# Experts' U and V rows in one gather of 8 KB rows, a ring of nine buffers, and weights worked out per four slots

## Chip, cores and metric

The kernel runs on one NeuronCore of a Trainium2 chip. The metric is device time in microseconds (us) of one execution. Engine names follow the profile: PE is TensorE (PEld its weight loads), DVE is VectorE, ACT is ScalarE, POOL is GpSimd, SP is SyncE; a "q" behind a name is the engine's queue of DMA issues.

## What is computed

One inference step of a two-layer diffusion backbone over 640 tokens (five tiles of 128; tile 0 holds prompt tokens, tiles 1 to 4 latent tokens), width 1024, all in float32. Layer 0 mixes tokens by windowed attention and a state-space scan, layer 1 by a gated recurrence. After the mixer each layer has a channel mixer of single-neuron experts, which is the part that the change touches:

```python
q = (x @ P['p_w_q'][l]).reshape(m, PEER_HEADS, 2, PEER_DKEY)
s = jnp.einsum('mhpd,hpnd->mhpn', q, P['p_sub_keys'][l])
top_s, top_i = lax.top_k(s, PEER_TOPK)                  # 8 heads, 2 x 128 keys, top 16 of each
cand_s = top_s[:, :, 0, :, None] + top_s[:, :, 1, None, :]
best_s, best_pos = lax.top_k(cand_s, PEER_TOPK)         # 16 of the 256 sums
gate = jax.nn.softmax(best_s, axis=-1)
act = gelu(einsum('pd,phkd->phk', x, u[expert])) * gate # u, v: 16384 rows of 1024 per layer
out = einsum('phk,phkd->pd', act, v[expert])
```

Each token picks 8 x 16 = 128 experts in each layer, and each expert is one row of U and one row of V, 4 KB each.

## The kernel before

The function project_and_peer holds one layer's output projection and its expert stage. Its work is written out by hand for each engine: every engine runs its own program in order, and semaphores order the engines against each other. A slot is one expert for each of a tile's 128 tokens (one per partition); a head has 16 slots, a tile 8 heads, a layer 5 tiles, hence 40 heads (STEPS, index g; t is the tile and i the head in it) and 640 slots.

Per slot, GpSimd issues two indirect gathers: the U rows into a ring of 8 buffers (L455) and, one head later, the V rows into a second ring of 8 (L463). VectorE multiplies U with the normed token (h2p, kept in PSUM) and sums: the dot (L555, in head). When a head's 16 dots are there, head works out softmax and the gelu with ScalarE's two exponentials (L558 to L571; L670 and L672 on ScalarE). ScalarE then turns each weight into a 128x128 diagonal matrix (L686, ring of 4), and TensorE multiplies that diagonal with the slot's V rows into an accumulator in PSUM (L785: the combine, four matmul records per slot). A U buffer is free after its dot (ufree), a V buffer after its combine (vfree).

Top-k for head g+2 (topk, L494 to L520) runs on VectorE as one block ahead of the dots of head g. The router's scores for the next tile (score, L724; four blocks of 16 matmul records) go over TensorE in two blocks of two, in the heads i = 4 and 5; ScalarE copies them to S, which has two buffers (L631). normed makes the next tile's token (L484, L485, in head 3), added puts the last tile's sum into x (L527, L540, in head 2).

At a layer's start TensorE does mix (transposes, layer 0 only), the output projection (project, L700: two halves for each of five tiles), the turn of the first token tile (L710) and the first scores. score(0,0) comes after project(1,1). VectorE runs projected(0), normed(0), projected(1), topk(0), topk(1) and then starts with head 0; projected(2), (3) and (4) lie between and inside the first two heads. GpSimd's first U gather waits for topk(0), its first V gather for the last projection (the semaphore mm). At the end of a layer the last 5 slots are weighted and added by VectorE (L534, L536) instead of TensorE, then come the sum, the gate and the addition to x (L538 to L540). In layer 0 the norms for layer 1 (normed_early, turn_early) are worked into the heads of the last tile.

SP's queue loads the router's rows (router_weights: 6 MB and 2 MB, L395 and L396), the gates and the modulation rows.

Of the kernel before, what the change touches and what calls it, by code (L numbers as in the profile page):

```python
# [9 lines left out]
ALU = mybir.AluOpType  # L10
# [3 lines left out]
P = 128  # L14
D = 1024
# [9 lines left out]
RING = 8  # L25
DIAGS = 4
# [40 lines left out]
class Link:  # L67
# [5 lines left out]
    def __call__(self, ins):  # L73
        ins.then_inc(self.sem.h, 1)
        self.n = self.n + 1
        self.eng.wait_ge(self.sem.h, self.n)

# [313 lines left out]
def router_weights(m, sp, l):  # L391

    for k in range(2):
        sp.dma_start(m.bcp[:, k, :], m.mod[l * 12 + 3 + k:l * 12 + 4 + k, :].to_broadcast([P, D])).then_inc(m.sems.pbc.h, 16)
    sp.dma_start(m.wqA[:, :, :], m.wqk_rows[l][:, 0:12, :]).then_inc(m.sems.pw.h, 16)  # L395
    sp.dma_start(m.wqB[:, :, :], m.wqk_rows[l][:, 12:16, :]).then_inc(m.sems.pw.h, 16)  # L396


def project_and_peer(nc, m, l, out):
# [5 lines left out]
    u_flat, v_flat = m.p_u.rearrange("l e d -> (l e) d"), m.p_v.rearrange("l e d -> (l e) d")  # L405
    x, ps = m.x, m.ps
    STEPS = TILES * PH
    bcs = (s.bc, s.bc1)
    early = {} if out else {(TILES - 1) * PH + 1 + t: t for t in range(TILES - 1)}
    BY_PE = TOPK - 5  # L410

    def count(g):

        return BY_PE if g == STEPS - 1 else TOPK

# [3 lines left out]

    with nc.Block() as block:  # L420
        @block.sync
        def _(sp):
            router_weights(m, sp, l)
            sp.wait_ge(so.ev.h, so.ev.at(2 * TILES))
            for c in range(2):
                sp.dma_start(m.gate[:, c, :], m.mod[l * 12 + 6 * c + 5:l * 12 + 6 * c + 6, :].to_broadcast([P, D])).then_inc(s.pgt.h, 16)
            sp.wait_ge(s.phr.h, s.phr.at(1))
            for k in range(2):
                sp.dma_start(m.bcp[:, k, :], m.mod[l * 12 + 9 + k:l * 12 + 10 + k, :].to_broadcast([P, D])).then_inc(s.pbc.h, 16)
# [12 lines left out]
        @block.gpsimd  # L442
        def _(pool):
            for g in range(STEPS + 1):
                for j in range(TOPK):
                    b = j % RING
                    if g < STEPS:
                        if j == 0:
                            pool.wait_ge(s.ix.h, s.ix.at(g + 1))
                            if g == 0 and rows:  # L450
                                pool.wait_ge(so.tp.h, so.tp.at(TILES))
                        if g * TOPK + j >= RING:
                            pool.wait_ge(s.ufree.h, s.ufree.at(g * TOPK + j - RING + 1))
                        e = m.idx[:, g // PH % 2, (g % PH) * TOPK + j:(g % PH) * TOPK + j + 1]
                        nc.gpsimd.indirect_dma_start(m.ur[:, b, :], None, u_flat, bass.IndirectOffsetOnAxis(ap=e, axis=0)).then_inc(s.ud[b].h, 16)  # L455
                    if g >= 1:
                        h = g - 1
                        if h == 0 and j == 0:
                            pool.wait_ge(so.mm.h, so.mm.at(2 * TILES))
                        if h * TOPK + j >= RING:  # L460
                            pool.wait_ge(s.vfree.h, s.vfree.at(h * TOPK + j - RING + 1))
                        e = m.idx[:, h // PH % 2, (h % PH) * TOPK + j:(h % PH) * TOPK + j + 1]
                        nc.gpsimd.indirect_dma_start(m.vr[:, b, :], None, v_flat, bass.IndirectOffsetOnAxis(ap=e, axis=0)).then_inc(s.vd[b].h, 16)  # L463

        @block.vector
        def _(dve):
            ch = Link(dve, s.cv)

            def projected(t):
                for b in range(2):  # L470
# [7 lines left out]
                    q = nc.vector.tensor_tensor(xv, xv, m.oproj[:, :], ALU.add)  # L478
                    q.then_inc(s.xup.h, 1)
# [7 lines left out]
            def topk(g):  # L487
                t, i = divmod(g, PH)
                S = m.S[:, t % 2, i * 2 * P:(i + 1) * 2 * P]
                if i % 2 == 0:  # L490
                    dve.wait_ge(s.pse.h, s.pse.at(4 * t + i // 2 + 1))
                for p in range(2):
                    a = S[:, p * P:(p + 1) * P]
                    ch(nc.vector.max(m.tv[:, p, 0:8], a))  # L494
                    nc.vector.max_index(m.ti[:, p, 0:8], m.tv[:, p, 0:8], a)  # L495
                    ch(nc.vector.match_replace(m.cs2[:, p * P:(p + 1) * P], m.tv[:, p, 0:8], a, LOWEST))
                    ch(nc.vector.max(m.tv[:, p, 8:16], m.cs2[:, p * P:(p + 1) * P]))  # L497
                    ch(nc.vector.max_index(m.ti[:, p, 8:16], m.tv[:, p, 8:16], m.cs2[:, p * P:(p + 1) * P]))  # L498
                nc.vector.tensor_copy(m.tif[:, :, :], m.ti[:, :, :])
                ch(nc.vector.tensor_tensor(m.cs[:, :].rearrange("p (a b) -> p a b", a=TOPK),  # L500
                                           m.tv[:, 0, :].unsqueeze(2).to_broadcast([P, TOPK, TOPK]),
                                           m.tv[:, 1, :].unsqueeze(1).to_broadcast([P, TOPK, TOPK]), ALU.add))
                ch(nc.vector.max(m.bv[:, 0:8], m.cs[:, :]))
                nc.vector.max_index(m.bp[:, 0:8], m.bv[:, 0:8], m.cs[:, :])
                ch(nc.vector.match_replace(m.cs2[:, :], m.bv[:, 0:8], m.cs[:, :], LOWEST))
                ch(nc.vector.max(m.bv[:, 8:16], m.cs2[:, :]))
                ch(nc.vector.max_index(m.bp[:, 8:16], m.bv[:, 8:16], m.cs2[:, :]))
# [35 lines left out]
            def head(g):  # L543
# [4 lines left out]
                for j in range(TOPK):  # L548
                    b = j % RING
                    if g == 0 and j == RING:  # L550
                        projected(3)
# [1505 lines left out]
```

## Time and profile before

| What | Value |
|---|---|
| Median of 3 runs | 4847.84 us (4845.53 to 4850.51) |
| Profiled execution, span | 4844.9 us |
| TensorE busy | 3902.5 us, 81% |
| VectorE busy | 3122.0 us, 64% |
| GpSimd busy | 2751.4 us, 57% |
| ScalarE busy | 1059.2 us, 22% |
| Gathers on GpSimd's queue | 1347.38 MB, 70.6% of 16 DMA engines' span |
| Mean rate of all transfers | 311 GB/s |

The busy times count matmuls, elementwise work and, for GpSimd, the making of descriptors. They are means over stages with different limits. Waiting isn't busy. The span is from the first to the last instruction.

### The profile page before, as it was taken

The numbers are of one execution on the slowest core, as the hardware profiler recorded it, in microseconds if no ns is written. First come the engines' busy times: TensorE is split into PE (matmuls) and PEld (weight loads), VectorE is DVE, ScalarE is ACT, GpSimd is POOL, SyncE is SP. The second block draws the span as 40 slices with busy tenths as digits, with TensorE's granted clock in tenths as the row PEclk, the third lists the DMA queues.
The fourth block names the chain that finished last, engine by engine and source line by source line (L and its number), as shares of the span: only waits on it lengthen the run. The fifth ranks groups of instructions, "written<-read, shape, count | busy, mean of one in ns | idle before, by whom it ended". The sixth has DMA issues, their size and how long they took to land. (4 is left out here: it accounts for less than half of the span.)

```text
span 4844.9 us, 42012 instructions
## 1 busy us (share of the span) xinstructions
PE 3902.5 (81%) x11980; PEld 1815.1 (37%) x11980; DVE 3122.0 (64%) x8296; ACT 1059.2 (22%) x2830; POOL 2751.4 (57%) x2982
## 2 busy tenths in 40 slices
PE   6786797877977878877689997788878779778777
PEld 4445552322322323322256665433323223223222
DVE  0144767777677677777346666577777776776774
ACT  2212421111111111111145554111111111111111
POOL 0112417777777777777532232067777777777776
PEclk8887999999999999999899998899999999999999
DMA  9332549999999999999901101299999999999999
GB/s 377 124 112 91 181 167 400 390 409 406 389 409 407 389 407 394 409 397 403 345 24 49 48 25 38 115 364 397 400 402 392 409 401 394 409 403 393 409 409 367
DMA packets 462545, 1508.44 MB, mean 311 GB/s; under 512 B 52994, under 2 KB 102218, under 8 KB 459516
## 3 DMA queue, kind: packets, MB, share of 16 engines
q0 software_dynamic: 372832, 1347.38, 70.6%
q1 hardware_dynamic: 87196, 141.82, 8.5%
q10 hardware_dynamic: 2304, 16.78, 0.8%
q8 instruction: 88, 1.44, 0.1%
q14 instruction: 125, 1.02, 0.1%
HBM read 1484.84 MB, written 20.94 MB: 311 GB/s over the span
## 5 line engine op out<-in xcount | busy, mean ns | idle before, releaser
L785 PE MATMUL psall<-work 128*128 128x512 f32 x5080 | 2425.4, 608 | 655.2 <-DMA work<-in_p_v,idx 583.6
L555 DVE CUSTOM_DVE_ANT_0 work<-work,psall 128x1024 f32<-128x1024 f32 x1280 | 1517.5, 1219 | 841.5 <-DMA work<-in_p_u,idx 841.0
L785 PEld LDWEIGHTS psall<-work 128*128 128x128 f32 x5080 | 884.7, 190 | 2188.5 <-issue 1118.7
L455 POOL DMA_INDIRECT work<-in_p_u,idx x1280 | 1220.0, 953 | 746.1 <-issue 335.1
L463 POOL DMA_INDIRECT work<-in_p_v,idx x1280 | 1222.1, 955 | 489.1 <-issue 321.1
L686 ACT ACTIVATE work<-ident,work 128x128 f32<-128x128 f32 x1270 | 483.4, 399 | 1910.6 <-PE psall L785 1878.7
L1597 PE MATMUL psall<-work 128*128 128x512 f32 x640 | 283.7, 596 | 15.3 <-ACT work L1689 11.5
L724 PE MATMUL psall<-work 128*128 128x512 f32 x640 | 278.2, 592 | 0.0
L724 PEld LDWEIGHTS psall<-work 128*128 128x128 f32 x640 | 121.6, 190 | 153.1 <-issue 153.1
L1597 PEld LDWEIGHTS psall<-work 128*128 128x128 f32 x640 | 119.3, 191 | 151.5 <-issue 151.5
L1570 POOL TENSOR_SCALAR work<-work 128x256 f32<-128x256 f32 x40 | 33.8, 844 | 240.6 <-ACT work L1681 240.6
L672 ACT ACTIVATE work<-work 128x16 f32<-128x16 f32 x80 | 17.2, 216 | 632.8 <-DVE work L561 632.8
L1793 DVE TENSOR_TENSOR work<-psall,work 128x128 f32<-128x128 f32 x560 | 116.5, 288 | 50.5 <-ACT work L1708 50.5
L700 PE MATMUL psall<-work 128*128 128x512 f32 x320 | 141.9, 602 | 1.2 <-PEq L1521 1.2
L1761 DVE TENSOR_TENSOR work<-psall,ident 128x128 f32<-128x128 f32 x40 | 11.7, 292 | 164.1 <-PE psall L1650 164.1
L1579 POOL TENSOR_TENSOR work<-work 128x256 f32<-128x256 f32 x40 | 29.1, 727 | 154.0 <-ACT work L1687 154.0
L555 DVE DVE_READ_ACCUMULATOR2_ANT work<- 128x1 f32 x1280 | 105.9, 83 | 0.0
L1766 DVE COPY_PREDICATED work<-lmask,psall 128x128 f32<-128x128 uint8 x280 | 84.5, 302 | 29.2 <-DVE work L1766 0.5
L963 PE MATMUL psall<-work 128*128 128x512 f32 (+2 forms) x320 | 99.5, 472 | 0.0
L631 ACT ACTIVATE work<-psall 128x512 f32<-128x512 f32 x40 | 23.6, 596 | 318.7 <-PE psall L724 318.7
L700 PEld LDWEIGHTS psall<-work 128*128 128x128 f32 x320 | 61.5, 194 | 77.1 <-issue 76.9
L1060 POOL MEMSET work<- 64x644 f32 x1 | 0.6, 629 | 150.1 <-POOLq L930 150.1
(296 smaller groups left out, 3825.0 us busy)
## 6 DMA issues: line engine op xcount, KB each, us to landing
work<-in_w_ada SPq DMA_DIRECT2D x96, 384.0 KB, 5.3
work<-in_p_u,idx POOLq DMA_INDIRECT x1280, 8.1
work<-in_p_v,idx POOLq DMA_INDIRECT x1280, 8.1
work<-in_o_w_in SPq DMA_DIRECT2D x40, 512.0 KB, 7.3
work<-in_p_w_qT SPq DMA_DIRECT2D x32, 512.0 KB, 8.1
wqk_rows<-work ACTq DMA_DIRECT2D x16, 1024.0 KB, 7.7
work<-in_w_ada SPq DMA_DIRECT2D x16, 768.0 KB, 10.0
work<-wqk_rows SPq DMA_DIRECT2D x2, 6144.0 KB, 19.5
```

The lines of the kernel that those rows point to most:

```text
L455: nc.gpsimd.indirect_dma_start(m.ur[:, b, :], None, u_flat, bass.IndirectOffsetOnAxis(ap=e, axis=0)).then_inc(s.ud[b].h, 16)
L463: nc.gpsimd.indirect_dma_start(m.vr[:, b, :], None, v_flat, bass.IndirectOffsetOnAxis(ap=e, axis=0)).then_inc(s.vd[b].h, 16)
L555: nc.vector.tensor_tensor_reduce(m.ur[:, b, :], m.ur[:, b, :], m.h2p[:, :], 1.0, 0.0, ALU.mult, ALU.add, m.d16[:, j:j + 1]).then_inc(s.ufr ...
L686: nc.scalar.activation(m.dgb[:, j % DIAGS, :], m.ident[:, :], ACT.Copy, scale=m.wt[:, t % 2, i * TOPK + j:i * TOPK + j + 1]).then_inc(s.dg ...
L700: q = nc.tensor.matmul(ps[bank(t) + b][:, :], m.mixT[:, t, k, :], m.ew[:, b, k, :], start=(k == 0), stop=(k == KC - 1))
L724: q = nc.tensor.matmul(ps[(2 if t == 0 else 6) + n % 2][:, :], m.phT[:, k, :], w[:, :, k * P:(k + 1) * P], start=(k == 0), stop=(k == KC - 1))
L785: q = nc.tensor.matmul(o[:, k * 512:(k + 1) * 512], m.dgb[:, j % DIAGS, :], m.vr[:, b, k * 512:(k + 1) * 512], start=(i == 0 and j == 0), ...
L963: q = nc.tensor.matmul(m.ps[n % 8][:, 0:width], m.hT[:, k, c * P:(c + 1) * P], m.ew[:, p % 2, k, 0:width], start=(k == 0), stop=(k == KC - 1))
L1570: nc.gpsimd.tensor_scalar(m.alf[:, b, t, :], m.raw[:, x, 256:512], 0.0, None, ALU.min)
L1597: nc.tensor.matmul(ps[0][:, :], m.hT[:, k, t * P:(t + 1) * P], m.ow[:, b, k, 0:4, :].rearrange("p g n -> p (g n)"), start=(k == 0), stop=( ...
L1766: q = nc.vector.copy_predicated(m.So[:, t, :], m.lmask[:, l, :], ps[5 + r // 4][:, (r % 4) * P:(r % 4 + 1) * P])
L1793: q = nc.vector.tensor_tensor(out_v, in_v, ref, ALU.subtract)
```

## The change

Eight edits, all in project_and_peer and in the memory plan in build:

1. On the host U and V are laid side by side (p_uv), so that an expert is one row of 8 KB. One gather per slot brings both into one of nine buffers (m.uv, RING = 9). A buffer is free after its combine (vfree).
2. Weights are worked out per four slots (GRP = 4): three small operations behind the fourth dot, an exponential on ScalarE, three more behind the next slot's dot. The softmax moves out: ScalarE's gate_exp works on the head's best scores as soon as they are there, and VectorE's gates divides by the sum at the end of the head two before.
3. topk is a generator of some 20 steps; two steps follow each dot of head g (three in head 2, from slot 6 on). S has one buffer.
4. The score blocks are cut into their eight matmuls. For the next tile, one goes behind every second combine in the heads 3 to 6; of tile 0, scores 2 and 3 go beside the first eight combines of heads 1 and 2.
5. All five projections are ahead of the first combine on TensorE, and projected(0) to (4) ahead of the first dot on VectorE. score(0,0) goes ahead of project(1,1).
6. The router's rows come in four loads of 2 MB; the last two wait for the last two half projections. The modulation rows go ahead of the gates.
7. added moves to head 1 (slot 10), normed to head 2 (slot 4), the early norms to slot 6. Diagonals have a ring of 6.
8. VectorE takes the last 4 slots of a layer instead of the last 5.

```diff
-RING = 8
-DIAGS = 4
+RING = 9
+DIAGS = 6
+GRP = 4
...
+            for n in range(2):
+                sp.wait_ge(so.mm.h, so.mm.at(2 * TILES - 1 + n))
+                sp.dma_start(m.wqk[2 + n], m.wqk_rows[l][:, 8 + 4 * n:12 + 4 * n, :]).then_inc(s.pw[2 + n].h, 16)
...
+            for n in range(N):
+                g, j = divmod(n, TOPK)
+                if j == 0:
+                    pool.wait_ge(s.ix.h, s.ix.at(g + 1))
...
+                if n == RING - 1:
+                    pool.wait_ge(so.mm.h, so.mm.at(2 * last))
+                if n >= RING:
+                    pool.wait_ge(s.vfree.h, s.vfree.at(n - RING + 1))
...
+                nc.gpsimd.indirect_dma_start(m.uv[n % RING], None, uv_flat, bass.IndirectOffsetOnAxis(ap=e, axis=0)).then_inc(s.ud[n % RING].h, 16)
...
+            def gates(g):
+                dve.wait_ge(s.gx.h, s.gx.at(g + 1))
+                ch(nc.vector.reciprocal(m.sr[:, :], m.sm[:, g % 2, :]))
+                ch(nc.vector.tensor_tensor(m.gt[:, g % 4, :], m.ge[:, g % 2, :], m.sr[:, :].to_broadcast([P, TOPK]), ALU.mult))
...
+            def before_exp(q):
...
+                dve.wait_ge(s.ufree.h, s.ufree.at(GRP * (q + 1)))
+                ch(nc.vector.scalar_tensor_tensor(out=e, in0=d, scalar=0.044715, in1=d, op0=ALU.mult, op1=ALU.mult))
+                ch(nc.vector.scalar_tensor_tensor(out=e, in0=e, scalar=1.0, in1=d, op0=ALU.add, op1=ALU.mult))
+                nc.vector.tensor_scalar(e, e, -50.0, None, ALU.max).then_inc(s.smx.h, 1)
+                return ch.mark(nc.vector.tensor_tensor(d, d, m.gt[:, g % 4, j:j + GRP], ALU.mult))
+
+            def after_exp(q, k):
...
+                dve.wait_ge(s.sme.h, s.sme.at(q + 1))
+                ch(nc.vector.tensor_scalar(e, e, 1.0, None, ALU.add))
+                ch(nc.vector.reciprocal(e, e))
+                nc.vector.tensor_tensor(m.w32[:, c], d, e, ALU.mult).then_inc(s.wr.h, 1)
...
+                ahead = topk(g + 2) if g + 2 < STEPS else ()
+                for j in range(TOPK):
+                    n = g * TOPK + j
+                    dot(n)
+                    if n % GRP == 0 and n:
+                        after_exp(n // GRP - 1, open_group)
+                    if n % GRP == GRP - 1:
+                        open_group = before_exp(n // GRP)
+                    if g != 2 or j >= 6:
+                        for _ in zip(range(3 if g == 2 else 2), ahead):
+                            pass
+                    if i == 1 and j == 10 and t >= 1:
+                        added(t - 1)
+                    if i == 2 and j == 4 and t < last:
+                        normed(t + 1)
+                    if early and t == last and 2 <= i < 2 + last and j == 6:
+                        normed_early(i - 2)
+                for _ in ahead:
+                    pass
+                if g + 2 < STEPS:
+                    gates(g + 2)
...
+                combine(n)
+                if g in (1, 2) and j < KC:
+                    score_piece(0, g + 1, j)
+                if 3 <= i < 7 and t < last and j % 2 == 0:
+                    score_piece(t + 1, i - 3, j // 2)
```

A program for ScalarE follows from these: per group of four one exponential, then four diagonals, each of which waits for the combine six slots before; between groups the copies of scores, the statistics and gate_exp.

## Rows read from the trace of the kernel before

**Rows 1.** Windows of the expert stage (us; busy time, instructions; clock, DMA share, GB/s).

```profile
core 0: us, PE busy (x) PEld busy (x) DVE busy (x) ACT busy (x) POOL busy (x), PEclk, DMA share, GB/s
1340.00:1440.00 100.00, 75.73 (x157) 26.33 (x156) 69.33 (x173) 14.94 (x42) 74.14 (x80) 1.00 1.03 409
1250.00:1300.00 50.00, 48.56 (x113) 21.11 (x112) 33.99 (x87) 9.09 (x25) 35.89 (x38) 1.00 0.96 370
```

**Rows 2.** Page, costliest groups: ScalarE's diagonals and its copies of scores.

```profile
L686 ACT ACTIVATE work<-ident,work 128x128 f32<-128x128 f32 x1270 | 483.4, 399 | 1910.6 <-PE psall L785 1878.7
L631 ACT ACTIVATE work<-psall 128x512 f32<-128x512 f32 x40 | 23.6, 596 | 318.7 <-PE psall L724 318.7
```

**Rows 3.** DMA view: packets, two queues (packets, MB), and the key loads.

```profile
DMA packets 462545, 1508.44 MB, mean 311 GB/s; under 512 B 52994, under 2 KB 102218, under 8 KB 459516
q8 instruction: 88, 1.44, 0.1%
q14 instruction: 125, 1.02, 0.1%
...
work<-in_p_keysT POOLq DMA_DIRECT2D x2, 1024.0 KB, 13.0
```

**Rows 4.** Windows: set-up loads of 6 KB rows; layer 1's long router rows.

```profile
30.00:40.00 10.00, 6.36 (x21) 0.40 (x24) 2.73 (x4) 0.00 (x0) 1.51 (x3) 0.50 1.02 415
3088.00:3092.00 4.00, 4.00 (x10) 1.71 (x9) 0.00 (x0) 0.00 (x0) 0.00 (x0) 1.00 1.00 424
```

**Rows 5.** GpSimd in order of time: both layers' first gathers, two in steady state.

```profile
680.35 1.03 POOL L455 DMA_INDIRECT work<-in_p_u,idx  x1 [135.76 <-DVE idx L520]
...
1399.68 0.94 POOL L463 DMA_INDIRECT work<-in_p_v,idx  x1 [0.30 <-issue]
1400.92 0.94 POOL L455 DMA_INDIRECT work<-in_p_u,idx  x1 [0.30 <-issue]
...
3131.43 1.04 POOL L455 DMA_INDIRECT work<-in_p_u,idx  x1 [135.47 <-DVE idx L520]
```

**Rows 6.** Issue to landing: the U gather issued at 680.35, that at 689.22.

```profile
DMA to landing us min/median/max: 4.3/4.3/4.3
...
DMA to landing us min/median/max: 6.1/6.1/6.1
```

**Rows 7.** TensorE and VectorE in order of time at layer 0's start.

```profile
662.83 7.03 PE L724 MATMUL psall<-work 128*128 128x512 f32 x16
...
670.57 27.63 PE L700 MATMUL psall<-work 128*128 128x512 f32 x64
...
670.53 0.29 DVE L494 MAX8 work<-work 128x8 f32<-128x128 f32 x1 [6.08 <-ACT work L631]
```

**Rows 8.** VectorE in order of time: last dot of a head, small operations, top-k.

```profile
1399.19 1.22 DVE L555 CUSTOM_DVE_ANT_0 work<-work,psall 128x1024 f32<-128x1024 f32 x1 [1.33 <-DMA work<-in_p_u,idx]
...
1400.45 0.17 DVE L558 TENSOR_TENSOR work<-work 128x16 f32<-128x16 f32 x1
...
1402.32 0.18 DVE L571 TENSOR_TENSOR work<-work 128x16 f32<-128x16 f32 x1
...
1412.13 0.17 DVE L520 TENSOR_SCALAR idx<-work 128x16 uint32<-128x16 f32 x1
```

**Rows 9.** TensorE and VectorE in order of time at the layers' ends.

```profile
2370.12 19.15 PE L785 MATMUL psall<-work 128*128 128x512 f32 x44 [0.45 <-ACT work L686]
...
2383.00 0.75 DVE L534 TENSOR_SCALAR work<-work 128x1024 f32<-128x1024 f32 x1 [13.36 <-DMA work<-in_p_v,idx]
...
2389.68 1.28 DVE L536 SCALAR_TENSOR_TENSOR work<-work 128x1024 f32<-128x1024 f32 x1 [0.91 <-DMA work<-in_p_v,idx]
...
2393.51 1.23 DVE L540 TENSOR_TENSOR x<-x,work 128x1024 f32<-128x1024 f32 x1
...
4840.63 1.22 DVE L540 TENSOR_TENSOR x<-x,work 128x1024 f32<-128x1024 f32 x1
```

More of the change, by code:

```diff
@@ L76, in __call__, with mark, until @@
         self.eng.wait_ge(self.sem.h, self.n)
+    def mark(self, ins):
+        ins.then_inc(self.sem.h, 1)
+        self.n = self.n + 1
+        return self.n
+    def until(self, n):
+        self.eng.wait_ge(self.sem.h, n)
     def close(self):
@@ L404, in project_and_peer, with landed, col @@
     rows = m.rows
-    u_flat, v_flat = m.p_u.rearrange("l e d -> (l e) d"), m.p_v.rearrange("l e d -> (l e) d")
+    uv_flat = m.p_uv.rearrange("l e d -> (l e) d")
     x, ps = m.x, m.ps
     STEPS = TILES * PH
+    N = STEPS * TOPK
+    GROUPS_N = N // GRP
+    BY_PE = N - GRP
     bcs = (s.bc, s.bc1)
[L409 to L414, printed above, removed]
+    early = not out
+    last = TILES - 1
     def bank(t):
         return 6 if t % 2 == 0 else 0
+    def landed(n):
+        return s.ud[n % RING].at(16 * (n // RING + 1))
+    def col(n):
+        return n % (2 * TOPK)
     with nc.Block() as block:
@@ new lines, in added @@
+                    for n in range(BY_PE, N):
+                        v, w = m.uv[n % RING][:, D:], m.w32[:, col(n):col(n) + 1]
+                        if n == BY_PE:
+                            dve.wait_ge(s.wr.h, s.wr.at(GROUPS_N))
+                            ch(nc.vector.tensor_scalar(m.ph[:, :], v, w, None, ALU.mult))
+                        else:
+                            ch(nc.vector.scalar_tensor_tensor(out=m.ph[:, :], in0=v, scalar=w, in1=m.ph[:, :], op0=ALU.mult, op1=ALU.add))
@@ L586, in _ @@
             projected(1)
-            topk(0)
-            topk(1)
+            for _ in topk(0):
+                pass
+            projected(2)
+            for _ in topk(1):
+                pass
+            projected(3)
+            projected(4)
+            for g in range(2):
+                gates(g)
             dve.wait_ge(s.pht.h, s.pht.at(1))
@@ L741, in turn_early, with combine @@
                 q.then_inc(s.tp.h, 1)
+            def combine(n):
+                o, b = m.acc[n // SLOTS % 2], n % RING
+                pe.wait_ge(s.dg.h, s.dg.at(n + 1))
+                pe.wait_ge(s.ud[b].h, landed(n))
+                for k in range(2):
+                    q = nc.tensor.matmul(o[:, k * 512:(k + 1) * 512], m.dgb[:, n % DIAGS, :], m.uv[b][:, D + k * 512:D + (k + 1) * 512],
+                                         start=(n % SLOTS == 0), stop=(n % SLOTS == SLOTS - 1 or n == BY_PE - 1), skip_group_check=True)
+                q.then_inc(s.vfree.h, 1)
             mix(0)
@@ new lines, in _ @@
+            pe.wait_ge(so.ev.h, so.ev.at(2 * TILES - 2))
+            for n in range(BY_PE):
+                g, j = divmod(n, TOPK)
+                t, i = divmod(g, PH)
+                if j == 0 and i == 0 and t == 1:
+                    pe.wait_ge(s.pse.h, s.pse.at(4))
+                if j == 0 and i == 0 and t >= 2:
+                    pe.wait_ge(s.accfree.h, s.accfree.at(t - 1))
+                combine(n)
[3 more added lines that the diff above has]
+                    score_piece(t + 1, i - 3, j // 2)
+                if i == 2 and j == 12 and t < last:
+                    turn(t + 1)
+                if early and t == last and 2 <= i < 2 + last and j == 14:
+                    turn_early(i - 2)
@@ L808, in project_and_peer @@
     s.pse.base += 4 * TILES
-    s.pw.base += 32
+    for q in s.pw:
+        q.base += 16
     s.pbc.base += 64
```

397 lines of the change are left out of this document (184 added, 213 removed).

## The prediction, made blind

> **What bounds the kernel now.** I read the stretches (what each engine and the DMA engines do) first, then the page's packet counts, then the order in time of GpSimd, TensorE and VectorE, and the landing times last. In an undisturbed stretch of the expert stage the DMA engines show a busy share of 1.03 and move 409 GB/s, while VectorE and TensorE are busy for 69 and 76 of 100 us [rows 1]: transfers set the pace there, 2.56 us for the megabyte that one slot (one expert for each of 128 tokens) needs in U and V. In a stretch where a burst of router scores goes over TensorE the rate falls to 370 [rows 1]: the V ring is then not freed in time. Two layers of 640 slots at 2.56 us would take 3277 us. Measured from the first gather to the end of the stage's last addition they take 1714.4 us (680.35 to 2394.74) and 1710.4 us (3131.43 to 4841.85) [rows 5, 9]. So some 148 us of the two stages are not transfer at full rate: start, score bursts and end. The change touches the rate and all three.
>
> **Part 1, rows of 8 KB.** Does a gathered 8 KB row travel as one packet? The page counts 462545 packets, 459516 of them under 8 KB [rows 3], which leaves 3029. That is exactly 16 stores of two router rows (2048 rows of 8 KB), two layers' two loads of long rows (512), the two key loads issued by GpSimd (256 rows of 8 KB) and queues q8 and q14 (88 and 125) [rows 3]. So 8 KB rows, GpSimd's among them, go whole. The rate: half a megabyte in 4 KB rows takes 1.282 us at 409 GB/s [rows 1]; three quarters in 6 KB rows ran at 415 in the set-up [rows 4], which is 1.895 us. The same step again gives 2.508 us for a megabyte in 8 KB rows, 418 GB/s. I take 2.51 us per slot. Ends: 2.56 (no gain) and 2.473, the 424 GB/s of the longest rows [rows 4].
>
> The Trainium skill ("DMA: Bandwidth & Descriptors", section Bandwidth, "Why small descriptors are slow") gives some 3 fixed cycles per packet on top of one per 32 bytes. By that 131 cycles per 4 KB become 129.5, a gain of 1.2% where the rows extrapolate to 2%, and the sum below would come to some 4800 us. No run here separates the two.
>
> **Part 2, one issue per slot.** GpSimd now issues a gather every 1.24 us (1399.68, 1400.92) [rows 5], 2.49 us for U and V: nearly as slow as the transfer, so that it can't catch up after a dip. After, one issue of 128 rows per slot should cost the same 1.24 of 2.51 us, off the path. If descriptors cost per byte it would be 2.49 and still be covered.
>
> **Part 3, the start.** Each half projection or score takes 6.9 us on TensorE (four in 27.63) [rows 7]. score(0,0) moves ahead of project(1,1), but the first top-k stays behind projected(1) on VectorE, whose second half (TensorE: 662.83 less 6.9 [rows 7], 1.3 for ScalarE's two copies of the turned token, two blocks of 6.9: 671.1; VectorE: two ops of 0.7) now ends at 672.6. Today top-k starts at 670.53 [rows 7] and the first gather follows 9.8 us later [rows 5]; so it comes at 682.4, 2.1 us later than now. Eight gathers of 1 MB follow at once, the ninth after project(3,1) at 699.8; they have landed at 708. But no slot is consumed until all projections are through (TensorE until 713.5, VectorE until 717), and top-k for head 2, whose first step stands behind the first dot, waits for score(0,1): 720.4 and a copy of 0.6 by ScalarE [rows 2], 721.2. From there each slot costs 1.26 for the dot (1399.19 to 1400.45) and two of some 20 top-k steps of 9.7 us in all (1402.50 to 1412.2) [rows 8], 2.23 us. The first four weights are ready at 731.6, the first combine ends at 734, and the tenth slot lands at 739.5. That is ten slots in 57 us, with the queue empty for 29 us of it; 56 in layer 1, which has no fifth mix. The moved loads (router rows 8 to 15, 4 MB) fall into that gap and cost nothing; without the gap they would cost 10 us per layer. SP's modulation rows now go ahead of the gates, and both arrive in the gap too.
>
> **Part 4, does a ring of nine feed the transfers?** A buffer is now held from the issue until its combine. Let a group's last slot land at T, with the others 2.51 apart before it. VectorE: dot 1.26, three small ops at 0.21 (ten of them in 2.05 [rows 8]), two top-k steps 0.97, the next slot's dot 1.26, three small ops: weights at T+5.0. ScalarE makes the first diagonal in 0.40 [rows 2]; TensorE needs 1.74 us per slot when fed (44 records, 11 slots, in 19.15 [rows 9]). So the group's first buffer is free at T+7.5. Its next content, six slots after T, must land at T+15.06 to leave no gap. A half-megabyte gather lands 4.3 us after its issue into an empty queue and 6.1 us behind others [rows 6]; for a megabyte that means 5.6 to 7.3, and I take 6.3, since about two others are in flight. T+13.9: 1.15 us to spare (1.8 to 0.1). The later three buffers have more.
>
> What eats that reserve: in the ten slots with top-k steps VectorE needs 2.23 and 0.35 of small ops, 2.58 us against 2.51, so it trails by up to 0.75. Over a head of 16 slots it needs 16 x 1.26 + 9.7 + 28 x 0.21 + 0.5 = 36.3 of 40.2 us: not the bound. A 128x1024 op takes 1.2 us (1.28 fused) [rows 9]. Hence, per layer, time lost in the transfer queue: five copies of h2 (1.2+0.3-1.15, 0.4 each), four times added (2.5+0.75-0.5-1.15, 1.65 each), four times normed (2.5+0.4+0.35-1.15, 2.1 each), and 4 us in heads 1 and 2, where TensorE carries a score piece beside each of eight slots (2.6 against 2.51) and VectorE three top-k steps per slot: 21 us. Layer 0 has four early norms at 1.7 on top: 28. With 0.1 us to spare it is 63 us more in all, with 1.8 some 21 less.
>
> The spread score pieces: in four heads of a tile 0.86 us goes behind every second combine; four slots then cost TensorE 4 x 1.74 + 1.72 = 8.7 of 10.0 us, hidden. If TensorE fell behind, a burst like the one at 370 GB/s would be back.
>
> New waits: at a head's end VectorE waits for ScalarE's exponential of the gates two heads on, with the next dot queued behind it; ScalarE issues it one group, 10 us, earlier. The second half of a group's weights waits for ScalarE's exponential, 0.2 us of work that starts a whole dot earlier. ScalarE's copy of a score waits for the top-k of the previous tile's same heads, done two heads before. I cost these at nothing; if ScalarE ran late by more than the reserve, each would count as in (c).
>
> **Part 5, the end.** Today the last V lands just before 2389.68 and the chain behind it takes 5.1 us, to 2394.74 [rows 9]. After, the last landing is followed by dot 1.3, three ops and an exponential 0.9, three ops 0.7, a multiple (0.75) and three fused ones (1.3 each), addition, gate and addition (1.25 each): 11.6 us. TensorE's part is done some 9 us earlier.
>
> **The sum.** Layer 0: 57 + 630 x 2.51 + 28 + 11.6 = 1677.9, and 2.1 of later start, against 1714.4: 34.4 us less. Layer 1: 56 + 1581.3 + 21 + 11.6 + 2.1 = 1672.0 against 1710.4: 38.4 less. The profiled execution's 4844.9 becomes 4772.1. It lies 2.9 us below the median of the runs, 4847.84, so I predict 4775.
>
> **Rivals.** (a) The rate does not rise, or rises by less: the 6 KB rows may have run better because SP issued them, not for their length. At 2.56 us 1260 slots cost 63 us more: 4838; half-way, some 4806. Against it stands only that the rate grows with the row in all three rows of [rows 1, 4]. The Trainium skill's rule of part 1 would land near the half-way case. It would also be the outcome if the 8 KB rows were cut up on the way, so that the change didn't do what it says; [rows 3] speak against that. Chance 0.16, half of it for each price.
> (b) The reserve of 1.15 us is nearly gone (landing 7.3 us after the issue), yet the loop still closes: 63 us, again 4838. Chance 0.10.
> (c) Slower: the ring loop itself becomes the bound. From a group's last landing to that of the second group behind it my steps give 7.5 + 0.1 + 6.3 + 2 x 2.51 = 18.9 us, where eight slots of transfer take 20.1. If semaphore hops and landing add 1.8 us to this chain, each of 160 such loops takes 0.6 to 0.7 us more, about 110, and the disturbances are no longer cushioned (30 times 1.1): 4920. It turns slower than now from some 1.4 us. For it: before, U and V had 16 buffers of half the size, U freed at the dot; now nine buffers wait for groups of four. Against it: each step has a row. Chance 0.11.
> (d) Better: 424 GB/s (47 us) and the longer reserve (21): down to 4707. Chance 0.08.
>
> **How the numbers follow.** The forecast holds 0.55, from about 4728 to 4800. Range 4705 to 4840: it takes in (d), most of (a) and (b), and leaves out (c) and the joint bad end of rate and reserve. About 0.2%, some 10 us, is what a measurement of this kernel tells from no change. Faster: forecast, (d) and most of (a) and (b), 0.82; same 0.07, from the ends of (a) and (b); slower 0.11, (c).
>
> **What would show it.** Stretches between the tiles' ends at 416 to 420 GB/s, with the same share of about 1.03, confirm part 1; 409 confirms (a). GpSimd's instructions at 0.94 us confirm part 2. A first gather near 682, then nine landings, an empty queue and the tenth landing near 740 confirm part 3. A rate below 415 in heads without added, normed or copies, with GpSimd waiting for TensorE's combine and the queue running dry in each group, says (b) or (c). An end chain near 12 us confirms part 5. I'm wrong at the root if VectorE shows no idle time in the ten top-k slots and trails over whole heads: then its 36.3 us were too few.

## The result, and the profile after

The changed kernel takes 4874.24 us (median, 4870.16 to 4881.81), the kernel before 4849.18 beside it: a ratio of 1.0055, interval 1.0041 to 1.0069. It is half a per cent slower, where 4775 was forecast. Its profiled execution has a span of 4868.4 us, 96.3 more than the forecast's 4772.1.

First the stretches; columns as in [rows 1]: busy time and count of each engine, then granted clock, share of the DMA engines, GB/s. The changed kernel:

```profile
860.00:950.00 90.00, 79.78 (x181) 33.46 (x180) 71.27 (x220) 14.91 (x51) 33.72 (x37) 1.00 1.01 417
1380.00:1460.00 80.00, 64.47 (x123) 26.99 (x124) 61.19 (x184) 13.66 (x47) 27.96 (x30) 0.84 0.96 377
...
2080.00:2330.00 250.00, 189.91 (x402) 80.58 (x401) 185.62 (x545) 45.92 (x151) 90.36 (x93) 0.87 0.97 384
...
4500.00:4780.00 280.00, 209.92 (x412) 86.16 (x411) 205.03 (x623) 40.62 (x144) 96.90 (x104) 0.88 0.98 392
```

and the kernel before in the same stretches:

```profile
860.00:950.00 90.00, 79.36 (x177) 32.10 (x177) 64.29 (x172) 12.83 (x35) 65.12 (x68) 1.00 1.01 398
1380.00:1460.00 80.00, 60.59 (x126) 21.00 (x125) 58.49 (x155) 12.43 (x35) 58.90 (x62) 1.00 1.03 409
...
2080.00:2330.00 250.00, 190.53 (x416) 70.72 (x414) 181.21 (x435) 46.57 (x127) 182.53 (x192) 0.99 1.01 400
...
4500.00:4780.00 280.00, 211.54 (x434) 73.16 (x432) 193.30 (x482) 43.30 (x122) 208.80 (x220) 1.00 1.03 409
```

The first stretch lies in heads in which TensorE also computes pieces of the next tile's scores. There the change does what was forecast: 417 GB/s at the full clock, against 398 before (the 398 holds a dip for the blocks of scores; [rows 1] has 409 for an undisturbed stretch). The other three lie in heads without pieces, and there it moves 377 to 392 GB/s where the kernel before had 400 to 409. The column that differs is TensorE's granted clock: 0.84 to 0.88 in place of 0.99 to 1.00. In the last two stretches TensorE's busy time is nearly the same, but it holds fewer matmuls (402 against 416, 412 against 434): each is slower.

Why is the clock lower? TensorE in order of time, in a head without pieces (start, duration, count, idle time before). Before:

```profile
1403.14 1.96 PE L785 MATMUL psall<-work 128*128 128x512 f32 x4 [0.60 <-DMA work<-in_p_v,idx]
1405.70 1.96 PE L785 MATMUL psall<-work 128*128 128x512 f32 x4 [0.60 <-DMA work<-in_p_v,idx]
```

After:

```profile
1423.30 17.07 PE L834 MATMUL psall<-work 128*128 128x512 f32 x32 [5.46 <-ACT work L726]
1444.93 9.63 PE L834 MATMUL psall<-work 128*128 128x512 f32 x16 [4.56 <-ACT work L726]
1455.23 7.13 PE L834 MATMUL psall<-work 128*128 128x512 f32 x16 [0.68 <-ACT work L726]
1466.76 8.83 PE L834 MATMUL psall<-work 128*128 128x512 f32 x16 [4.39 <-ACT work L726]
```

Before, the weights of a whole head lay ready, and a combine (four records) followed each landing of V, with 0.6 us between. After, four combines (16 records) come in one burst when the group's weights are there (the first line holds two groups without a pause between), and TensorE then mostly waits 4.4 to 5.5 us for the next group. A burst after the short wait of 0.68 takes 7.13 us, close to four times the 1.74 of [rows 9]; after the long ones 8.83 and 9.63. The stretches inside the first of these bursts:

```profile
1418.00:1423.00 5.00, 0.00 (x0) 0.00 (x0) 3.88 (x14) 0.36 (x2) 0.94 (x1) 0.97 1.01 423
1423.30:1427.00 3.70, 3.70 (x5) 1.63 (x6) 3.10 (x9) 0.82 (x3) 0.00 (x0) 0.50 1.01 421
1427.00:1430.00 3.00, 3.00 (x6) 1.21 (x5) 2.48 (x11) 0.00 (x0) 0.94 (x1) 0.58 0.84 289
1430.00:1434.00 4.00, 4.00 (x11) 1.80 (x10) 3.83 (x15) 1.49 (x5) 2.10 (x3) 1.00 0.98 365
```

After the idle stretch the burst runs at a granted clock of 0.50, the lower of the two levels (1.2 and 2.4 GHz); in the stretch from 1430 it is at 1.00 again. The DMA engines still move 421 GB/s when it starts; 4 us later they are at 289, since no new gather was issued. GpSimd shows that:

```profile
1418.11 0.94 POOL L474 DMA_INDIRECT work<-in_p_uv,idx  x1 [0.78 <-PE psall L834]
1427.35 0.94 POOL L474 DMA_INDIRECT work<-in_p_uv,idx  x1 [8.31 <-PE psall L834]
1430.34 0.94 POOL L474 DMA_INDIRECT work<-in_p_uv,idx  x1 [2.05 <-PE psall L834]
1432.06 0.94 POOL L474 DMA_INDIRECT work<-in_p_uv,idx  x1 [0.78 <-PE psall L834]
```

A buffer comes free when TensorE has combined it: the first 4.05 us after the burst began (1427.35 less 1423.30), the second 2.99 later, the third 1.72. The 1.72 is the forecast's 1.74; the first two are the same work with the clock at 0.50 and 0.58.

Start and end went nearly as forecast. GpSimd's first and tenth gather of layer 0, which answer to [rows 5], and VectorE's last dot and last addition, which answer to [rows 9]:

```profile
679.48 1.03 POOL L474 DMA_INDIRECT work<-in_p_uv,idx  x1 [138.08 <-DVE idx L563]
...
731.31 0.94 POOL L474 DMA_INDIRECT work<-in_p_uv,idx  x1 [33.29 <-PE psall L834]
```

```profile
2395.48 1.22 DVE L573 CUSTOM_DVE_ANT_0 work<-work,psall 128x1024 f32<-128x1024 f32 x1 [1.24 <-DMA work<-in_p_uv,idx]
...
2405.56 1.22 DVE L613 TENSOR_TENSOR x<-x,work 128x1024 f32<-128x1024 f32 x1
```

The tenth gather is issued 51.8 us after the first (679.48, 731.31), where 51.6 was worked out (682.4, 734); the last addition ends 11.3 us after the last dot begins (2395.48, 2406.78), where 11.6 was. From the tenth issue to the last dot, 630 slots, layer 0 takes 1664.2 us (forecast 1614.8) and layer 1 1659.0 (1607.8): 49.4 and 51.2 more. That is the whole miss (100.6 against 96.3, as the first gather came 2.9 us earlier than forecast), and it lies in the ring loop.

### The profile page after: what moved, and what is told of

Same layout as the page of the kernel before. It is cut to its first block and busy times, and to the rows that moved or that the text cites. A ratio compares the mean times of both kernels' runs of the same rounds, so it can differ in the third digit from the quotient of the medians.

```text
span 4868.4 us, 43296 instructions
## 1 busy us (share of the span) xinstructions
PE 3917.8 (80%) x11988; PEld 1938.2 (40%) x11988; DVE 3262.0 (67%) x9814; ACT 1045.4 (21%) x3152; POOL 1523.2 (31%) x1702
## 5 line engine op out<-in xcount | busy, mean ns | idle before, releaser
L834 PE MATMUL psall<-work 128*128 128x512 f32 x5088 | 2489.6, 637 | 650.6 <-ACT work L726 626.2
L573 DVE CUSTOM_DVE_ANT_0 work<-work,psall 128x1024 f32<-128x1024 f32 x1280 | 1558.7, 1218 | 715.0 <-DMA work<-in_p_uv,idx 709.3
L474 POOL DMA_INDIRECT work<-in_p_uv,idx x1280 | 1214.1, 949 | 2472.9 <-PE psall L834 2139.7
L834 PEld LDWEIGHTS psall<-work 128*128 128x128 f32 x5088 | 1007.5, 203 | 2069.0 <-issue 1198.8
L726 ACT ACTIVATE work<-ident,work 128x128 f32<-128x128 f32 x1272 | 406.4, 390 | 726.9 <-DVE work L594 725.4
L719 ACT ACTIVATE work<-work 128x4 f32<-128x4 f32 x320 | 66.1, 207 | 2026.1 <-DVE work L582 2026.1
L801 PE MATMUL psall<-work 128*128 128x512 f32 x640 | 325.1, 597 | 2.5 <-ACT work L684 1.3
L1679 PE MATMUL psall<-work 128*128 128x512 f32 x640 | 283.0, 595 | 15.5 <-ACT work L1771 11.8
L801 PEld LDWEIGHTS psall<-work 128*128 128x128 f32 x640 | 123.9, 194 | 160.4 <-issue 156.8
L1679 PEld LDWEIGHTS psall<-work 128*128 128x128 f32 x640 | 119.1, 191 | 151.3 <-issue 151.3
L771 PE MATMUL psall<-work 128*128 128x512 f32 x320 | 141.4, 603 | 1.2 <-PEq L1603 1.2
L1843 DVE TENSOR_TENSOR work<-psall,ident 128x128 f32<-128x128 f32 x40 | 11.6, 291 | 161.9 <-PE psall L1732 161.9
L771 PEld LDWEIGHTS psall<-work 128*128 128x128 f32 x320 | 61.7, 194 | 78.0 <-issue 78.0
L1681 PEld LDWEIGHTS psall<-work 128*128 128x128 f32 x640 | 77.8, 192 | 19.1 <-issue 19.1
L184 PE MATMUL psall<-work 128*128 128x128 f32 x512 | 65.1, 286 | 16.1 <-DMA work<-in_p_w_qT 15.9
L486 DVE TENSOR_TENSOR work<-psall,gate 128x512 f32<-128x512 f32 x20 | 13.8, 691 | 95.7 <-PE psall L771 95.7
```

Of the source, the lines that this page charges most:

```text
L474: nc.gpsimd.indirect_dma_start(m.uv[n % RING], None, uv_flat, bass.IndirectOffsetOnAxis(ap=e, axis=0)).then_inc(s.ud[n % RING].h, 16)
L573: nc.vector.tensor_tensor_reduce(u, u, m.h2p[:, :], 1.0, 0.0, ALU.mult, ALU.add, m.d32[:, col(n):col(n) + 1]).then_inc(s.ufree.h, 1)
L719: nc.scalar.activation(m.e32[:, c], m.e32[:, c], ACT.Exp, scale=-2.0 * GELU_C).then_inc(s.sme.h, 1)
L726: nc.scalar.activation(m.dgb[:, n % DIAGS, :], m.ident[:, :], ACT.Copy, scale=m.w32[:, col(n):col(n) + 1]).then_inc(s.dg.h, 1)
L771: q = nc.tensor.matmul(ps[bank(t) + b][:, :], m.mixT[:, t, k, :], m.ew[:, b, k, :], start=(k == 0), stop=(k == KC - 1))
L801: q = nc.tensor.matmul(ps[(2 if t == 0 else 6) + n % 2][:, :], m.phT[:, k, :], m.wqk[n][:, :, k * P:(k + 1) * P], start=(k == 0), stop=(k ...
```

## Experiments

The theory (A): pauses between bursts lower TensorE's clock, the cold bursts free the buffers late, and the ring loop has no reserve for that. Rivals: the loop is too long even at the full clock (B); or rate, GpSimd or VectorE's order hold the heads without pieces (C).

**Filling the pauses.**

```diff
+            def fill(t, i, j):
+                if j % GRP != GRP - 1 or (3 <= i < 7 and t < last) or (t == 0 and i in (1, 2) and j < KC):
+                    return
...
+                for _ in range(2):
+                    nc.tensor.matmul(ps[6][:, 0:512], m.ident[:, :], m.gate[:, 1, 0:512], start=True, stop=True)
...
                 combine(n)
+                fill(t, i, j)
```

So behind every fourth combine of the heads without pieces stand two matmuls whose result is not used. (The lines left out of fill skip the last group of a few heads, and wait until the bank of PSUM that the fill writes, and the modulation row that it reads, are there.)

> The changed kernel, with two matmuls of 512 columns on constant data put on TensorE behind every fourth combine in the heads that carry no score pieces (heads 0, 1, 2 and 7 of a tile, all heads of the last tile); their result is not used. Theory A (TensorE's clock): in those heads TensorE pauses 3 to 5 us between groups of four, is granted 0.5 of its clock afterwards, and the first two combines of the group take 4.0 and 3.0 us instead of 1.95 and 1.72; this makes the ring loop longer than eight transfers. With the pause filled the granted clock stays at 0.97 or more throughout, the stretches without pieces move 408 to 418 GB/s instead of 377 to 400, and the time falls from 4874 to 4790 to 4815 us. Theory B (nine buffers are too few for groups of four at any clock): more work on TensorE changes nothing or costs a little, 4870 to 4890. Theory C (the transfers themselves are slower in those heads): 4870 to 4880.

Measured: 4804.21 us, ratio 0.9911 (0.9892 to 0.9930). The stretches in this run:

```profile
1380.00:1460.00 80.00, 70.77 (x160) 29.75 (x160) 65.34 (x197) 13.82 (x49) 30.88 (x32) 1.00 1.01 411
...
4500.00:4780.00 280.00, 246.18 (x551) 103.51 (x550) 204.84 (x606) 43.11 (x152) 105.72 (x110) 0.99 1.01 414
```

TensorE in order of time (L851 is the fill):

```profile
1420.19 7.13 PE L834 MATMUL psall<-work 128*128 128x512 f32 x16 [1.28 <-ACT work L726]
1427.16 1.88 PE L851 MATMUL psall<-gate,ident 128*128 128x512 f32 x4
1430.06 7.13 PE L834 MATMUL psall<-work 128*128 128x512 f32 x16 [1.02 <-ACT work L726]
```

Work whose result nobody uses makes the kernel 70 us faster: pauses are 1.0 to 1.3 us, each burst takes 7.13, and the rate is 411 to 414. (A) holds; (B) and (C) would have left the time where it was. It does not hold for all of the miss: 4804 is still 29 us above the forecast's 4775.

**Pauses alone, in the kernel before.** Rows, buffers, weights and order as before; TensorE only waits for four V landings before the first of four combines.

```diff
-                    pe.wait_ge(s.vd[b].h, ...)
+                    if j % 4 == 0:
+                        for w in range(j, min(j + 4, count(g))):
+                            pe.wait_ge(s.vd[w % RING].h, ...)
```

> The kernel before, with one wait added: TensorE begins the combines of a group of four slots only when the fourth V has landed, so that its pauses go from 0.6 us per slot to some 3 us per four slots. Rows, buffers, weights and order stay as before. If pauses lower the granted clock: in 1340 to 1440 it falls from 1.00 to 0.85 to 0.92, bursts of four combines take 8 to 10 us in place of 7.1, and the time rises to 4860 to 5000 (V's buffers are also held longer). If the clock fell for another reason that came with the change (long rows, one transfer for U and V, VectorE's order): it stays at 0.98 to 1.00 here, and the time at 4845 to 4900 by the longer hold alone.

Measured: 4969.43 us, ratio 1.0254 (1.0229 to 1.0279). Two stretches:

```profile
860.00:950.00 90.00, 73.93 (x159) 31.10 (x158) 57.02 (x151) 12.63 (x34) 58.31 (x62) 0.94 0.92 360
...
1340.00:1440.00 100.00, 78.30 (x154) 32.18 (x155) 77.23 (x217) 16.11 (x43) 74.89 (x79) 0.90 1.03 409
```

TensorE in order of time:

```profile
1392.27 7.10 PE L787 MATMUL psall<-work 128*128 128x512 f32 x16 [1.43 <-DMA work<-in_p_v,idx]
1402.51 8.80 PE L787 MATMUL psall<-work 128*128 128x512 f32 x16 [3.14 <-DMA work<-in_p_v,idx]
1412.75 7.10 PE L787 MATMUL psall<-work 128*128 128x512 f32 x16 [1.44 <-DMA work<-in_p_v,idx]
1422.99 8.80 PE L787 MATMUL psall<-work 128*128 128x512 f32 x16 [3.14 <-DMA work<-in_p_v,idx]
```

Of the change only the grouping of the combines is in this kernel, and the clock of [rows 1]'s stretch falls from 1.00 to 0.90. In these lines bursts behind pauses of 3.1 us take 8.80, those behind 1.4 us 7.10: a cold burst ends later, shortens the next pause, and so the two alternate. The rate in that stretch stays at 409: the buffers there have the reserve for a burst that is 1.7 us longer. Most of the time is lost in the heads with scores (360 against 398 in the stretch from 860), where V's buffers are now held longer; no run separates the longer hold from the lower clock there. So in this kernel a lower clock cost nothing where the loop had reserve.

**Weights per two slots**, which undoes one part of the change.

```diff
-GRP = 4
+GRP = 2
```

(ScalarE's side work keeps its place, as twice as many groups go by.)

> The changed kernel with weights per two slots in place of four, without any fill; the last two slots of a layer go over VectorE instead of four, so that the end is some 2.6 us shorter per layer. If pauses of TensorE between groups lower the granted clock, halved groups halve the pauses (3.5 of 5 us busy) and the clock in heads without pieces goes from 0.84 to 0.9 back to 0.97 and more; GpSimd's wait for the combine falls. VectorE then has 56 in place of 28 small ops of 0.21 us per head, 36.3 plus 5.9, 42.2 us for 16 slots, against 40.2 of transfer: it becomes the bound, 2 us per head, and the time is 4850 to 4950 at a high clock. If the clock has nothing to do with the pauses, it stays near 0.87 in those heads and VectorE's ops come on top: over 4950. If VectorE's ops hide better than my sum says: 4790 to 4850, clock high.

Measured: 4786.40 us, ratio 0.9876 (0.9861 to 0.9891), the lowest median of all. TensorE in order of time:

```profile
1415.17 3.70 PE L834 MATMUL psall<-work 128*128 128x512 f32 x8 [1.18 <-ACT work L726]
1420.23 3.70 PE L834 MATMUL psall<-work 128*128 128x512 f32 x8 [1.36 <-ACT work L726]
1426.03 3.70 PE L834 MATMUL psall<-work 128*128 128x512 f32 x8 [2.09 <-ACT work L726]
```

One stretch without pieces:

```profile
1690.00:1800.00 110.00, 77.96 (x165) 30.58 (x164) 98.64 (x345) 20.84 (x71) 39.83 (x42) 0.97 1.00 408
```

Two lines of the page (the dots, and the gathers' issues):

```profile
L573 DVE CUSTOM_DVE_ANT_0 work<-work,psall 128x1024 f32<-128x1024 f32 x1280 | 1557.4, 1217 | 310.4 <-DMA work<-in_p_uv,idx 305.8
...
work<-in_p_uv,idx POOLq DMA_INDIRECT x1280, 13.0
```

Pauses of 1.2 to 2.1 us, a clock of 0.97, 408 GB/s. My sum for VectorE was too high: it is busy for 98.6 of 110 us, 36.1 per head, not 42.2, and still waits 306 us for landings; a dependent small op takes 0.16 to 0.20, and several run beside the top-k steps that follow. The last line (issue to landing, median) is 8.6 us in the changed kernel: now gathers are issued 4.4 us earlier and wait in the queue, so groups of two give the loop reserve as well as clock.

Which of the two counts? The same with the earlier start (below) and one fill matmul behind each pair:

> As the kernel with groups of two and the earlier dots, and one fill matmul (0.86 us) behind every second combine of the heads without score pieces (3.44 + 0.86 of 5.0 us). If the granted clock of 0.95 to 0.98 that is left in those heads with groups of two still costs time: the clock goes to 1.00, their rate from 405 to 411 up to 412 to 417 GB/s, and the time to 4758 to 4770. If VectorE's blocks of 2.5 us (added, normed, the copy) are what is left: the same as without the fill, within 4 us. If the fill is in the way of the next pair: 5 to 30 us more than without.

Measured: 4802.36 us (4787.81 without the fill). Its clock is 1.00 in 1340 to 1440 against 0.93 without, the rate 409 against 408: with reserve in the loop the rest of the clock is worth nothing. The 14.6 us are lost at the start of each layer, where the first fill matmul, and the combines behind it, wait for the modulation row that the fill reads:

```profile
730.58 2.04 PE L852 MATMUL psall<-gate,ident 128*128 128x512 f32 x2 [9.89 <-DMA gate<-mod_rows]
```

In layer 1 this wait is 8.70 us. From the 65th gather to the last dot the layers take 1489.8 and 1492.8 us with this fill, 1493.3 and 1492.1 without: there it neither costs nor gains.

**More fill.** Four matmuls in place of two.

> The same fill with four matmuls instead of two behind every fourth combine of the heads without score pieces, so that TensorE there is as full as beside the pieces (8.7 of 10 us). If what is left of the low clock with two (0.94 to 0.97 in some stretches, 390 to 405 GB/s there) still costs time, the clock rises to 0.98 and more, those stretches to 410 and more, and the time falls to 4788 to 4800. If what is left is the ring loop itself (the blocks of added, normed and copies that VectorE puts between groups), the clock rises but the time stays at 4800 to 4808. If the fill is by now in the way of the next group's combines, it goes up: 4808 to 4820.

Measured: 4833.44 us, ratio 0.9972 (0.9961 to 0.9983). TensorE in order of time:

```profile
1436.88 7.03 PE L834 MATMUL psall<-work 128*128 128x512 f32 x16
1443.75 3.60 PE L851 MATMUL psall<-gate,ident 128*128 128x512 f32 x8
1447.18 7.03 PE L834 MATMUL psall<-work 128*128 128x512 f32 x16
```

The third answer, and more: a fill matmul takes 0.86 us, not the 0.43 that I had in mind (as two records), so four fill the whole pause. A burst begins every 10.30 us, 2.575 per slot; TensorE is now the bound, at a clock of 1.00.

**Row length alone**, without the fill and with it: two gathers of 4 KB rows into the halves of the same buffer.

```diff
-  indirect_dma_start(m.uv[n % RING], None, uv_flat, ...)
+  indirect_dma_start(m.uv[n % RING][:, 0:D], None, u_flat, ...)
+  indirect_dma_start(m.uv[n % RING][:, D:], None, v_flat, ...)
```

> The changed kernel with U and V in tables of their own again and two gathers of 4 KB rows per slot, both into the slot's one buffer. It undoes the row length alone. In heads with score pieces, where transfers bind, the rate should fall from 416 to 420 to 409 GB/s if the row length sets it; it should stay at 416 to 420 if the gain came from the smaller load on GpSimd or from less traffic. A slot's second issue comes 1.24 us after its first, which lengthens the ring loop as well: 4910 to 4970 us in all.

> The fill kernel (two matmuls) with U and V fetched as two gathers of 4 KB rows into the halves of the same buffer: the row length alone, with the clock of TensorE restored. If the long rows are worth what the stretches with pieces say (2.56 against 2.51 us per slot, 1260 slots): 4804 plus 63 is 4867, the even stretches at 405 to 409 GB/s. By the 1.2 per cent that the Trainium skill's page DMA: Bandwidth & Descriptors (section Bandwidth) gives for fixed cycles per packet, an estimate: some 4842. If the row length gives nothing: 4800 to 4808. GpSimd then issues twice per slot, 1.9 to 2.5 of 2.56 us; if it can't keep up after a wait for a buffer, 20 to 40 us more in every case.

Measured: 4944.5 us without the fill (one run; 70 more than the change), 4896.92 with it (93 more than the fill). An even stretch with pieces, with the fill and short rows, then with the fill and long rows:

```profile
4000.00:4050.00 50.00, 43.50 (x101) 18.43 (x99) 37.74 (x118) 7.52 (x25) 36.56 (x39) 0.97 1.02 407
```

```profile
4000.00:4050.00 50.00, 44.25 (x100) 18.59 (x100) 38.86 (x119) 8.19 (x28) 18.72 (x20) 1.00 1.01 416
```

1.049 MB at 407 take 2.576 us, at 416 2.521: 0.055, times 1260 slots 70 us. The other 23 are within what two issues per slot were allowed to cost (GpSimd is busy for 36.6 of 50 us), but no run separates them. The fixed cycles per packet that the Trainium skill states ("DMA: Bandwidth & Descriptors", section Bandwidth) come to 1.2 per cent for this change of row, some 38 us, an estimate; the runs show 70 to 93.

**A shorter ring**, `RING = 8` in place of 9, without and with the fill.

> The changed kernel with a ring of eight buffers instead of nine, nothing else. If the ring loop bounds the heads without score pieces and nearly bounds the others (theories A and B), one buffer less puts one more transfer of 2.5 us into the loop of eight slots: 21.4 instead of 20.1 us in heads with pieces, some 25 instead of 22.3 in the others, 160 loops, 5080 to 5200 us. If the transfers themselves are slow there (theory C) and the loop has slack, at most 4890.

> Eight buffers in place of nine, with the fill of two matmuls. With eight buffers the two groups in the ring are the whole ring, and the length of the loop shows undamped. By the steps of the forecast (first buffer free 7.5 us after the group's last landing, 6.3 to land, three more slots of 2.51) eight slots take 21.3 in place of 20.1 us: 1.2 us, 160 times, is 190, and 4804 plus 190 some 4995. If the loop is longer than these steps even at the full clock: 5100 to 5300, each 100 us standing for 0.6 us of loop. If the clock has no part in the loop: as without the fill, 5370 to 5400.

Measured: 5387.0 (one run) and 5360.97 us. The ring loop is the bound, as (A) and (B) say, and more steeply than either was priced. GpSimd's first issues of three successive groups with the fill:

```profile
1708.14 0.94 POOL L474 DMA_INDIRECT work<-in_p_uv,idx  x1 [5.40 <-PE psall L834]
...
1717.77 0.94 POOL L474 DMA_INDIRECT work<-in_p_uv,idx  x1 [1.50 <-PE psall L834]
...
1730.21 0.94 POOL L474 DMA_INDIRECT work<-in_p_uv,idx  x1 [4.24 <-PE psall L834]
```

Eight slots take 22.1 us (1708.14 to 1730.21) where my steps give 21.3. The mean over the kernel is longer: 557 us more than with nine buffers and the fill, 3.5 per loop, where 1.2 was expected. I don't have the rest apart: TensorE now pauses for transfers too, where no fill stands (the clock is 0.91 in 1700 to 1800), so this run did not give the full-clock length that it was made for.

**An earlier start.** Head 0's dots run ahead of the last tile's addition of its projection; the top-k steps among them move to its seventh dot and later.

```diff
-            projected(4)
...
+                    if g == 0 and j == 5:
+                        projected(4)
```

> The changed kernel with head 0's dots started ahead of projected(4), which goes behind the sixth dot, and top-k for head 2 moved to the dots from the seventh on, three steps each. It tells what the order of all projections ahead of the first dot costs. In the changed kernel TensorE is through with projections and scores at 717.4 us, and the first combine comes at 727.3, since the first weights are missing. With weights ready at some 710 the first combine should come at 717 to 719 and the queue start again 8 to 10 us earlier in each layer: 4853 to 4860 us. If the start is off the path, no change: 4870 to 4876.

> The two fill matmuls behind every fourth combine and the earlier first dots together. If the two losses are separate (clock in the heads, order of work at the start), the gains add: the 70 us of the fill kernel and the 15 us of the start kernel give 4785 to 4793. If the fill already mended part of the start, since it also warms the first heads, they overlap: 4797 to 4805. If the stage is by now held by something behind both, nothing is gained over the fill alone: 4803 to 4808.

> Weights per two slots and the earlier first dots together. The tenth gather of a layer was issued at 719.1 with the earlier dots, at 727.05 with groups of two, at 731.31 in the changed kernel. If the earlier start is worth its 8 us per layer beside groups of two: 4786 less 9 to 15, 4771 to 4778. If groups of two already have what there is to gain at the start: 4783 to 4790.

Measured: alone 4858.75 us (15 less than the change), with the fill 4795.16 (9 less than the fill), with groups of two 4787.81 (no change against 4786.40). The tenth gather is issued at 719.1 in place of 731.31 in the first of these. In the last, from the first gather to the tenth takes 42.1 us in place of 48.1 (layer 0), but from there to the last dot 1632.5 in place of 1625.9: the gain is given back in the heads, and early: the 25th gather is issued 79.9 us after the first in place of 79.7. What takes it there I can't say.

## Why the prediction was wrong

- **Part 1 (rows of 8 KB) was nearly right.** The page of after, answering to [rows 3]:

```profile
DMA packets 278821, 1508.53 MB, mean 310 GB/s; under 512 B 32578, under 2 KB 81802, under 8 KB 111420
...
q0 software_dynamic: 188512, 1347.29, 68.7%
```

167401 packets are now of 8 KB or more, 3029 were before: the rows go whole. Even stretches at the full clock show 411 to 420 GB/s, where 416 to 420 was forecast. Where dots wait for their landing, they begin 2.49 us apart (929.85, 932.35, 934.83 in the changed kernel), where 2.51 was forecast; before, a combine followed each landing of V every 2.56 us (1403.14, 1405.70).
- **Part 2 was right in kind**: GpSimd's issue takes 0.95 us (1.24 with its gap) and is off the path.
- **Part 3 was right on the length of the start** (51.8 us against 51.6), though the first gather came at 679.48, not 682.4. TensorE is idle for 9.9 us ahead of the first combine and takes 16.91 us for the first 32 records in place of some 14.3, which I had not seen coming; the dots began earlier than I had put them and made up for it.
- **Part 4 failed, in one term**: "TensorE needs 1.74 us per slot when fed", read from a burst at the full clock [rows 9], was used for bursts behind pauses; nothing was put down for the clock. Set against the fill kernel at the same place: group landed 1415.39, first buffer free 1422.45, so T+7.1, second T+8.8 (forecast T+7.5 and T+9.2). In the changed kernel: 1418.49, 1427.35 and 1430.34, so T+8.9 and T+11.9. The chain is 1.8 to 3.1 us longer, the reserve was 1.15. Weights are ready 4.3 us after T in both (1419.70, 1422.82; forecast 5.0): VectorE was no part of it. (The forecast's own steps add up to T+4.75 and T+6.9, not T+5.0 and T+7.5, so that it had erred on the safe side.) The lines for T and for the buffers, fill kernel first; GpSimd's in the changed kernel are those above:

```profile
1415.39 1.22 DVE L573 CUSTOM_DVE_ANT_0 work<-work,psall 128x1024 f32<-128x1024 f32 x1 [1.27 <-DMA work<-in_p_uv,idx]
1422.45 0.94 POOL L474 DMA_INDIRECT work<-in_p_uv,idx  x1 [4.04 <-PE psall L834]
1424.16 0.94 POOL L474 DMA_INDIRECT work<-in_p_uv,idx  x1 [0.78 <-PE psall L834]
...
1418.49 1.22 DVE L573 CUSTOM_DVE_ANT_0 work<-work,psall 128x1024 f32<-128x1024 f32 x1 [1.26 <-DMA work<-in_p_uv,idx]
```

- How much time that is: with the fill the ring loop (tenth issue to last dot) takes 1635.6 us in layer 0 (735.89 to 2371.47) and 1620.5 in layer 1 (3172.28 to 4792.77). That gives back 28.6 and 38.5 us, two thirds of the 100.6 that it was too long. The other third, 20.8 and 12.7 us, is not shown to be the clock's. Even with groups of two, with a clock of 0.97 and reserve in the loop, the loop takes 1625.9 and 1625.8, 11 and 18 more than forecast: no run shows why a mean slot stays longer than the 2.49 of undisturbed landings.
- **Part 5 was right**: 11.3 us, which is what its steps add up to (the forecast wrote 11.6).
- **The rivals.** The place was (c)'s, the ring loop, and its turning point, a chain some 1.4 us longer, fits a result that is half a per cent slower. Its cause was not: I had put hops and landings there and gave it 0.11. (The 63 us of (b) don't come out of its terms: the 30 disturbances at 1.05 us each make 32.) The chance of (c) was too low because every duration of TensorE that I took stands at the full clock; [rows 4] has a stretch at 0.50, but I read only its rate, and nowhere did I ask what the new grouping makes of the time between bursts. The score pieces, which I called a cost that is hidden, were what kept the clock up in their heads (1.00 in the first stretch above).
- The Trainium skill ("Perfetto Trace Analysis", section Matmul Optimizations) says that TensorE scales its power with its utilization, so that matmuls should go back to back in batches. Here the measurement differs, and it decides: the batch of four is what lost the clock (0.90 in the kernel before with the pauses added), while singles with 0.6 us between them kept it (1.00). What counted was the pause that the batch leaves behind.

Most of the gain that I had counted exists: with groups of two the same change takes 4786.40 us, 11 from the forecast. That it comes so near is in part luck: the ring loops are 29 us longer than forecast, and a shorter start and end make up for some of it.

## What to carry to other kernels

When a change gathers small pieces of work of TensorE into larger groups, work out the pause between the groups as well as the work, and look whether a burst's duration, taken from an unbroken stretch, will still hold. If the loop that the burst frees has less reserve than a burst at half the clock takes longer, choose the smaller group or fill the pause with work that has to be done anyway; work without use comes second, and only as much as the pause holds. Beside any rate, read the granted clock of the same stretch.

## What I had not expected of the hardware

- In the lines above, bursts of 16 records of 128x512 took 7.10 to 7.13 us behind pauses of 0.7 to 1.4 us and 8.80 to 9.63 behind 3.1 to 4.6; inside the burst from 1423.30, the granted clock was 0.50 up to 1427, 0.58 up to 1430 and 1.00 after.
- The mean granted clock hides this: 0.919 over the whole span against 0.965 before, for a loop whose first two combines took 7.04 us in place of 3.44.
- Gathered rows of 8 KB in place of 4 KB are worth 2.2 per cent of rate on one core (416 against 407 GB/s, one pair of stretches in kernels that differ only in row length).
